# An encoder layer with convolution and dilated attention: modulation halves over three projections, and a new order inside the projection

## What was changed

The twelve halves are spread four each over the second, third and fourth projections: loaded at iterations 1, 5, 9, 13, multiplied at iterations 4, 8, 12, 16. The 16 casts of the first attention move to the second projection. In every projection VectorE does the sums of tile g-2 ahead of the x product of tile g; GpSimd does the roots of g-2 ahead of the shift of g, and the gain of g-2 ahead of the root of g+1; ScalarE squares x of g+1 ahead of the squares of Q and K of g-2 in all iterations, not in the first three alone. Some loads and small operations around the residual stage move by an iteration or two, x tiles of the residual are loaded four ahead instead of five, the first convolution transpose is issued ahead of the first loads of V, and at the start of the feed-forward part four weight loads and the x load of block 1 come ahead of the remaining weights, and the engines wait for less.

```diff
--- before.py
+++ after.py
@@ -34,7 +34,7 @@
 
 CONV_AT = (9, 13, 23, 29, 43, 49, 59, 63)
 
-MOMENTS_AT = (64, 66, 68, 70, 70, 73, 74, 74, 77)
+MOMENTS_AT = (64, 66, 68, 69, 71, 73, 74)
 
 X2AHEAD = 7
 
@@ -345,7 +345,7 @@
 
             def ada_half(h):
                 q.wait_ge(T.d_wah, 16 * (h + 1))
-                q.wait_ge(T.v_qkT, NT + h + 1)
+                q.wait_ge(T.v_qkT, NT * (h // 4 + 1) + h % 4 * 4 + 1)
                 for kk in range(8):
                     i = mm(pp[0:NB, 5, 0:256], sc[:, kk, :], wah[:, kk, :], kk == 0, kk == 7)
                 i.then_inc(T.p_adh, 1)
@@ -383,8 +383,8 @@
                     for kk in range(8):
                         i = mm(pp[:, bank, :], hT[:, kk, :], w_in_sb[col // 512][:, kk, :], kk == 0, kk == 7)
                     i.then_inc(T.p_in, 1)
-                    if name == "K" and NT + 2 <= g < NT + 14:
-                        ada_half(g - NT - 2)
+                    if name == "K" and g >= NT and g % 4 == 2:
+                        ada_half((g - NT) // 4)
 
             def s4(g):
                 q.wait_ge(T.g_qb, g + 1)
@@ -399,8 +399,8 @@
                     q.wait_ge(T.a_yT, g)
                 if g < NT:
                     q.wait_ge(T.v_ada, {1: 5}.get(g, 6) if g > 0 else 4)
-                if NT <= g <= NT + 12:
-                    q.wait_ge(T.v_adh, g - NT)
+                if g >= NT:
+                    q.wait_ge(T.v_adh, (g - NT + 3) // 4)
                 for c in range(8):
                     i = e.transpose(out=ptv(tbank(g))[:, c * 128:(c + 1) * 128], in_=qkbs[g % 2][:, c * 128:(c + 1) * 128],
                                     identity=ident[:])
@@ -761,13 +761,11 @@
                 for it in range(NT + 2):
                     if (1 if b == 0 else 2) <= it < NT + 1:
                         s2(b * NT + it - 1)
-                    if it + 1 < NT and (b == 0 or it > 0) and it < 3:
+                    if it + 1 < NT and (b == 0 or it > 0):
 
                         s1(b * NT + it + 1)
                     if 0 <= it - 2 < NT:
                         s3(b * NT + it - 2)
-                    if 3 <= it and it + 1 < NT:
-                        s1(b * NT + it + 1)
                 for un in range(8):
                     for t in range(10):
                         exp(b * 8 + un, t)
@@ -801,11 +799,11 @@
                 for n in range(2):
                     q.wait_ge(T.p_dn, (blk + 1) * NFF)
                     q.wait_ge(T.d_o[1], 16 * blk)
+                    stored(q, NB - 1, (4, 5))
                     e.activation(out=ot[1][:, n * 512:(n + 1) * 512], in_=pp[:, 2 + n, :],
                                  func=AF.Copy).then_inc(T.a_fc, 1)
 
             q.wait_ge(T.a_z, NB * 13)
-            stored(q, NB - 1, (4, 5))
             for J in range(NBLK * NFF):
                 blk, j = divmod(J, NFF)
                 q.wait_ge(T.p_gu, J + 1)
@@ -1041,15 +1039,16 @@
                     q.wait_ge(T.p_O, 2 * b * NT)
                 n = (b + 1) * NT
                 for it in range(NT + 2):
+                    if 0 <= it - 2 < NT:
+                        s3(b * NT + it - 2)
                     if (0 if b == 0 else 1) < it < NT:
                         s1(b * NT + it)
                     if 0 <= it - 2 < NT:
-                        s3(b * NT + it - 2)
                         scale_k(b * NT + it - 2)
                     if b == 0 and it in (4, 5):
                         ada(it)
-                    if b == 1 and 4 <= it < 16:
-                        ada_half(it - 4)
+                    if b > 0 and it % 4 == 0 and it > 0:
+                        ada_half(4 * b + it // 4 - 5)
                     if 0 <= it - 3 < NT:
                         s4(b * NT + it - 3)
                     if 0 <= it - 2 < NT:
@@ -1093,12 +1092,11 @@
                     moments(b, i)
                 for i in range(NT):
                     residual(b, i)
-                    if b + 1 < NB and i in (9, 12):
-                        s1((b + 1) * NT + (i - 9) // 3)
+                    if b + 1 < NB and i in (10, 13):
+                        s1((b + 1) * NT + (i - 10) // 3)
                     if b + 1 == NB and i in (3, 5):
                         prologue(0, (i - 3) // 2)
 
-            a3_over(q, NB - 1)
             q.wait_ge(T.a_z, NB * 13)
 
             def empty(blk):
@@ -1106,6 +1104,7 @@
                     q.wait_ge(T.p_dn, (blk + 1) * NFF)
                     q.wait_ge(T.d_gateF, 16 * (blk // 8 + 1))
                     q.wait_ge(T.d_o[0], 16 * blk)
+                    stored(q, NB - 1, (4,))
                     e.tensor_tensor(out=ot[0][:, n * 512:(n + 1) * 512], in0=pp[:, n, :],
                                     in1=gateF[:, n * 512:(n + 1) * 512], op=ALU.mult).then_inc(T.v_fm, 1)
 
@@ -1148,8 +1147,7 @@
 
             def load_ada_half(h):
                 q.wait_ge(T.p_adh, h)
-                if h == 0:
-                    q.wait_ge(T.a_yc, NT)
+                q.wait_ge(T.a_yc, NT * (h // 4 + 1))
                 c0 = 3 * D + 256 * h
                 e.dma_start(out=wah[:], in_=w_ada[:, c0:c0 + 256].rearrange("(k p) n -> p k n", p=128)
                             ).then_inc(T.d_wah, 16)
@@ -1251,6 +1249,8 @@
                 if b == 0:
                     root(0)
                 for it in range(NT + 2):
+                    if 0 <= it - 2 < NT:
+                        roots(b * NT + it - 2)
                     if (0 if b == 0 else 2) <= it < NT:
                         shift(b * NT + it)
                     if it == 1:
@@ -1262,14 +1262,12 @@
                     if b == 0 and it == 1:
                         load_taps()
                     if 0 <= it - 2 < NT:
-                        roots(b * NT + it - 2)
+                        gain(b * NT + it - 2)
                     if (0 if b == 0 else 1) <= it and it + 1 < NT:
                         root(b * NT + it + 1)
-                    if 0 <= it - 2 < NT:
-                        gain(b * NT + it - 2)
-                    if b == 1 and 3 <= it < 15:
-                        load_ada_half(it - 3)
-                    if b > 1 and it >= 2:
+                    if b > 0 and it % 4 == 1 and it < 16:
+                        load_ada_half(4 * b + it // 4 - 4)
+                    if b > 0 and it >= 2:
 
                         precast(16 * (b - 1) + it - 2)
                     if b == 0 and it >= 10:
@@ -1279,10 +1277,6 @@
                 e.memset(UT[:, :, 15:16], 0.0).then_inc(T.g_halo, 1)
                 e.memset(UT[:, :, 144:145], 0.0).then_inc(T.g_halo, 1)
                 a1_over(q, b)
-                if b == 0:
-                    for m in range(16):
-                        q.wait_ge(T.p_pv, 4 * m + 4)
-                        precast(m)
                 group(b, 0)
                 for i in range(3):
                     z(b, i)
@@ -1293,12 +1287,12 @@
                     affine(b, i)
                     if i == 4:
                         group(b, 3)
-                    if b + 1 < NB and i == 9:
+                    if b + 1 < NB and i == 12:
                         root((b + 1) * NT)
-                    if b + 1 < NB and i == 11:
+                    if b + 1 < NB and i == 13:
                         root((b + 1) * NT + 1)
-                    if b + 1 < NB and i in (12, 15):
-                        shift((b + 1) * NT + (i - 12) // 3)
+                    if b + 1 < NB and i >= 14:
+                        shift((b + 1) * NT + i - 14)
                     if b + 1 == NB and i in (6, 8):
                         prologue(0, (i - 6) // 2)
 
@@ -1500,19 +1492,19 @@
                         store_v(b * NT + it - 2)
                     if b == 0 and it in (4, 5):
                         store_mod(it)
-                    if b == 1 and 3 <= it < 15:
-                        bias_half(it - 3)
-                    if b == 1 and 4 <= it < 16:
-                        store_mod_half(it - 4)
+                    if b > 0 and it % 4 == 2 and it < 16:
+                        bias_half(4 * b + it // 4 - 4)
+                    if b > 0 and it % 4 == 0 and it > 0:
+                        store_mod_half(4 * b + it // 4 - 5)
                     if b == 0 and 10 <= it < 14:
                         store_w_in((3, 4, 1, 0)[it - 10])
                 q.wait_ge(T.v_t1, (b + 1) * NT)
                 q.wait_ge(T.g_hb, (b + 1) * NT)
                 load_E(b, 0)
                 load_E(b, 1)
+                transpose_u(b, 0)
                 v_places_free(q, b)
                 load_V(b, 0)
-                transpose_u(b, 0)
                 q.wait_ge(T.g_qb, (b + 1) * NT)
                 e.dma_start(out=bdw[:], in_=b_dw[0:1, :].partition_broadcast(128)).then_inc(T.d_bdw, 16)
                 load_V(b, 1)
@@ -1556,26 +1548,24 @@
                     load_mod(0, 1)
                     load_w("g", 1)
                     load_w("u", 1)
-                    load_w("g", 3)
                 for i in range(NT):
                     store_x1(b * NT + i)
```

(26 more changed lines are left out.)

## The program it belongs to

```python
mod = jax.nn.silu(c) @ w_ada[l] + b_ada[l]
shift_m, scale_m, gate_m, shift_f, scale_f, gate_f = [
    m[:, None, :] for m in jnp.split(mod, N_MOD, axis=-1)]

h = _modulate(_rms_norm(x, g_mix[l]), shift_m, scale_m)      # h * (1 + scale) + shift
proj = h @ w_in[l]                                           # 1024 -> 2560
a, g, q, k, v = jnp.split(proj, split_at, axis=-1)           # 512 each
y_conv = _conv_module(a, g, w_dw[l], b_dw[l], g_conv_ln[l], b_conv_ln[l])
y_att = _dilated_attention(q, k, v, g_q[l], g_k[l]).astype(x.dtype)   # rms norm of q and k per head of 64
mix = jnp.concatenate([y_conv, y_att], axis=-1) @ w_out[l]
x = x + gate_m * mix

h = _modulate(_rms_norm(x, g_ffn[l]), shift_f, scale_f)
f = (jax.nn.silu(h @ w_gate[l]) * (h @ w_up[l])) @ w_down[l]  # 1024 -> 2816 -> 1024
x = x + gate_f * f
```

## Baseline

| what | value |
|---|---|
| time, median (lowest to highest) of 3 runs | 3597.48 us (3592.63 to 3968.52) |
| profiled execution: its own time, span | 3593.49 us, 3592.5 us |
| TensorE matmul busy | 3220.0 us (90%) |
| VectorE, ScalarE, GpSimd busy | 37%, 36%, 31% |
| mean granted TensorE clock, the 8 cores | 0.962 to 0.971 |
| chain that ended last: matmuls; loads of `wah` | 63%; 2% |
| TensorE busy of 50 us: at 550, 600, 650, 700 us (second projection) | 36.75, 28.71, 36.37, 34.32 us |
| the same at 1000, 1050, 1100 us (third projection) | 47.53, 45.71, 44.05 us |
| the same at 150, 200 us (first projection) | 37.88, 40.05 us |
| matmuls and transposes, 300 to 400 us (first attention) | 628 + 596 |
| the same, 1550 to 1650 us (fourth attention) | 682 + 650 |
| TensorE's waits, 1690 to 1800 us (start of the feed-forward part) | 9.1 us for `actT`, 4.4 us for `xt` |
| x tile loads, issue to landing, median: first, second, third, fourth projection | 3.9, 6.0, 5.0, 5.8 us |

### Its profile

How to read it: one execution, slowest core, us unless ns; L and a number is a source line. 1 busy time by engine, 2 the same in 40 slices (tenths; PEclk the granted TensorE clock), 3 DMA queues, 4 the chain that set the end, 5 groups by cost and what they waited for, 6 DMA issues and landing times.

```text
span 3592.5 us, 67975 instructions; the slowest of 8 cores (3563.6 to 3592.5 us)
## 1 busy us (share of the span) xinstructions
PE 3220.0 (90%) x25616; PEld 2127.3 (59%) x25616; DVE 1333.3 (37%) x2184; ACT 1284.0 (36%) x2191; POOL 1122.2 (31%) x855
## 2 busy tenths in 40 slices
PE   2877876788898879988899999999999999999998
PEld 0435532345344644454577777777777777777776
DVE  1565743346654565557322222222222222222221
ACT  1336632247444754477222222222222222222221
POOL 2551454421575056705121222212121221212121
PEclk7999997899999999999999999999999999999999
DMA  9448763344845565468711112111121112211110
GB/s 178 103 120 170 171 209 79 70 100 117 265 115 125 131 215 147 103 145 256 210 54 36 54 36 75 47 45 54 36 71 36 56 40 54 71 37 54 36 54 30
DMA packets 313105, 359.73 MB, mean 100 GB/s; under 512 B 202280, under 2 KB 257176, under 8 KB 308816
## 3 DMA queue, kind: packets, MB, share of 16 engines
q1 hardware_dynamic: 286928, 317.36, 31.5%
q0 software_dynamic: 25856, 38.02, 7.3%
HBM read 270.55 MB, written 117.01 MB: 108 GB/s over the span
## 4 chain that ended last, share of the span: by engine, by line
PE 64%; DMA 9%; DVE 9%; POOL 7%; issue 6%; ACT 3%; SPq 2%; DVEq 0%; POOLq 0%; another core or an unknown queue 0%; ACTq 0%
PE pp L334 63%; POOL s_small L1181 3%; DMA s_wah<-w_ada 2%; DVE s_t L891 2%; DMA s_xt<-x 2%; ACT s_PT L704 2%; POOL s_hb L1172 1%; DMA x1s<-s_xt 1%; DMA s_wa<-w_ada 1%; DVE s_cv L995 1%; DVE s_tq L928 1%; SPq L1475 1%; DMA s_UT<-s_Us 1%; DVE s_Us L911 1%; DVE s_o_sb L980 1%
## 5 line engine op out<-in xcount | busy, mean ns | idle before, releaser
L1116 DVE TENSOR_TENSOR s_actT<-pp,s_sgB 128x256 bf16<-128x256 f32 x704 | 295.7, 424 | 1265.2 <-ACT s_sgB L813 1206.8
L334 PE MATMUL pp<-s_h2T,s_wg 128*128 128x256 bf16 x5632 | 732.5, 273 | 4.4 <-DVE s_xt L1020 4.4
L334 PE MATMUL pp<-s_h2T,s_wu 128*128 128x256 bf16 x5632 | 732.0, 273 | 0.0
L334 PE MATMUL pp<-s_wd,s_actT 128*128 128x512 bf16 x2816 | 723.2, 379 | 9.1 <-DVE s_actT L1116 9.1
L813 ACT ACTIVATE s_sgB<-pp 128x256 f32<-128x256 f32 x704 | 269.6, 383 | 1275.5 <-PE pp L334 1171.1
L334 PEld LDWEIGHTS pp<-s_h2T,s_wg 128*128 128x128 bf16 x5632 | 552.1, 98 | 219.3 <-issue 5.4
L334 PE MATMUL pp<-s_w_in_sb,s_hT 128*128 128x512 bf16 x2560 | 597.4, 391 | 54.3 <-DVE s_qkb L920 47.7
L334 PEld LDWEIGHTS pp<-s_h2T,s_wu 128*128 128x128 bf16 x5632 | 552.3, 98 | 65.0
L334 PEld LDWEIGHTS pp<-s_w_in_sb,s_hT 128*128 128x128 bf16 x2560 | 250.4, 100 | 372.0 <-issue 111.6
L334 PEld LDWEIGHTS pp<-s_wd,s_actT 128*128 128x128 bf16 x2816 | 275.5, 98 | 192.8 <-issue 10.2
L1248 POOL TENSOR_TENSOR s_hbB<-s_t1B,s_modm 128x1024 bf16<-128x1024 f32 x64 | 150.3, 2348 | 736.3 <-DVE s_t1B L1030 736.3
(11 more groups left out here) (115 smaller groups left out, 3046.0 us busy)
## 6 DMA issues: line engine op xcount, KB each, us to landing
s_xt<-x SPq DMA_DIRECT2D x128, 512.0 KB, 6.9
x1s<-s_xt SPq DMA_DIRECT2D x64, 512.0 KB, 8.3
s_x1b<-x1s SPq DMA_DIRECT2D x32, 1024.0 KB, 6.2
out<-s_ot SPq DMA_DIRECT2D x64, 512.0 KB, 3.1
vscr<-s_v_sb SPq DMA_DIRECT2D x128, 192.0 KB
s_V<-vscr SPq DMA_DIRECT2D x32, 768.0 KB, 8.5
s_w_in_sb<-wib SPq DMA_DIRECT2D x12, 1024.0 KB, 8.9
s_V<-vscr SPq DMA_DIRECT2D x48, 192.0 KB, 4.4
```

Source lines behind the costliest of these rows:

```text
L334: return e.matmul(o, lhsT=l, rhs=r, start=st, stop=sp, skip_group_check=True)
L1116: e.tensor_tensor(out=actT[J % 5][:], in0=pp[:, 4 + J % 4, 256:512], in1=sgB[J % 2][:], op=ALU.mult).then_inc(T.v_act, 1)
```

## A guess before measuring

A ring of about 12.3 us a tile, with a second of 11.5 to 12.5 us, was to bound the projections. Terms -77, +8, +59, +12, -8, -9, -4 gave about -19 us: 3580 us, range 3525 to 3625 us.

## Timing with the edit

The edit cost 3.5% of the run time.

The changed kernel is slower: ratio 1.0346 to the kernel before, 95% interval 1.0322 to 1.0369 (median 3720.32 us, the profiled execution 3714.26 us with a span of 3713.2 us). Ratios compare fast executions only, without the slower ones in which the cores of one die ran at a lower clock. The forecast was 3580 us, with a range of 3525 to 3625 us.

The account below looks back on a forecast made before the run.

Parts of the forecast that it names:

- the ring from one K product over squares, sums, roots, shift, transposes and products to the next: Projections: shift of tile g waits for roots of g-2, which need that tile's K product; about 12.3 us a turn.
- The length of the ring: Projections: squares 0.60, sums 1.21, roots 0.2 + 2.93, shift 2.35, transposes 0.45, products 1.84 each, handovers 0.9: about 12.3 us.
- The second projection: Second projection: the wait for half loads goes, 11 x (12.4 - 19.4) = -77 us; its other tiles +8.
- The first projection: First projection: about six tiles now at 10.3 us lengthen, +12 us; later ones, with the taps' expansion, are at 12.3 already.
- Between the projections: Outside the projections: first attention without weight casts -8 us, feed-forward start with fewer waits -9, first convolution transpose earlier -4.
- The way to slower that it named: All four projections: x loads landing in over 7 us make the x-load ring 14 us, 1.5 us a tile more, near 3670 us.
- its chance of 0.05: Whole kernel: chance 0.05 given to a result slower by over 2%.
- largest terms stood 59 against 77 us: Projections: third and fourth lose 32 x 1.85 = +59 us; the second gains 11 x (12.4 - 19.4) = -77 us.
- its time without any ring, 3465 us: Whole kernel: if the rings did not bind, tiles would stay at 10.5 us and the time be near 3465 us.

## Review

### Why the prediction was wrong

**The main cause.** The changed kernel is 3.46% slower as most projection tiles take 14.8 or 15.9 us, where they took 10.5 us before in the third and fourth projections. GpSimd's shift of tile g stands behind the roots of tile g-2, and these need the K product of g-2, while TensorE transposes tile g ahead of the Q and K products of g-1. That closes a ring of one tile. With the orders of all three engines in the projection put back and all else as changed, the kernel took 0.9773 of the time before (interval 0.9749 to 0.9796, 3513.11 us); with that one swap on GpSimd made in the kernel before, it took 3706.68 us, against 3595.89 us without it.

**That there is a ring, and its members: right.** The prediction named the ring from one K product over squares, sums, roots, shift, transposes and products to the next, and the chain after shows these steps and no others.

**The length of the ring: the term that failed.** The prediction took 12.3 us a tile; in the changed kernel it came to 14.8 or 15.9 us, 15.4 us in the middle. By its sum the four projections would have taken 757 us together, from the first sums of the squares of Q and K to the last; they took 888.5 us, and these 132 us are nearly the whole miss of 140 us. The error has two parts.

The larger part is TensorE's clock, about 2.3 us. The prediction didn't price the waiting of TensorE for the shift: it took transposes at 0.45 and the Q and K products at 1.84 us each, from rows in which TensorE had hardly waited and the granted clock was 1.00. Behind most waits of 3.4 us the granted clock is 0.50 to 0.52 (1.2 GHz); transposes take 0.9 to 1.0 us, and Q and K together 4.8 to 5.9 us instead of 3.7. With 14 matmuls of 512 columns put into that gap 40 of 60 tiles took 13.0 us, with the clock at 1.00 over each; the five tiles of the changed kernel that took 13.1 us had it at 1.00 as well. The page "TensorE: Matmul & The Clock Gate" of the Trainium skill, section "HAM oscillation — how this bites in real kernels", describes a kernel that waits for a load in every tile and starts the next one cold each time. The trace agrees for most tiles, with 0.50 behind the wait, but not for all: behind one wait of 3.44 us the clock stayed at 1.00. The wait is in a ring, so slower products delay the next shift.

The smaller part is VectorE beside GpSimd, 0.8 us. The first step of the roots, 16 columns, was priced at 0.20 us, as it took in the kernel before. In the new order VectorE's x product (1.28 us, two SBUF inputs) starts 0.3 us ahead of this step, which then takes 1.02 us and ends with the x product. With VectorE's x product alone put back ahead of the sums the step took 0.20 us and the kernel 3648.3 us. Most tiles then took 13.6 to 14.0 us, 1.5 us less: 0.8 us from the step, and the rest as less of the ring ran at the low clock. The page "GPSIMD Engine Reference" of the Trainium skill, section "1. Specifications", says that GpSimd shares its SBUF interfaces with VectorE and contends with instructions of two SBUF inputs; the trace agrees, 1.02 against 0.20 us. The parts add up: with the x product put back ten tiles had the clock at 1.00 throughout and took 12.2 or 12.3 us, just what the prediction summed; 0.8 more is 13.1, as in the changed kernel's tiles at full clock, and 2.3 more is 15.4.

**A second ring that it did not name.** With GpSimd's shift alone put back ahead of the roots, the changed kernel took 3653.55 us, still 140 us more than with all three orders put back. By that run's chain VectorE's sums ahead of the x product close another ring: K product, squares, sums, x product, shift, roots, K scaled, next K product. From the second projection on, most of its tiles took 12.1 us, and those with the product of a modulation half 16.3 to 18.5 us. The swap on GpSimd is therefore enough for a slower kernel, but undoing it alone is not enough for a fast one.

**The second projection: right on its cause.** The prediction gave -77 us there, eleven tiles at 12.4 us that no longer wait for their load at 19.4. The wait for the load did go. With the orders of before the projection went from 259.5 to 162.9 us; in the changed kernel, with its longer ring, only to 225.9 us.

**The first projection: wrong for the same reason, and misread.** The prediction added 12 us, for about six tiles at 10.3 us, and held that tiles with the taps' expansion, at 12.3 us already, would not grow. Only four of its 15 tiles were under 12 us, at 9.5 to 11.4 us, and the mean was 12.4 us. They went to 14.8 and 15.9 us in the main; the projection grew by 33.0 us.

**Between the projections: close by luck.** It gave -21 us for the attention, the transpose of the convolution and the start of the feed-forward part, and the slowest cores show -19.4 us. The mean of the eight cores fell by 9.4 us only. The piece from the fourth projection to the first feed-forward product fell by 10.8 us, as forecast (-9). The first attention, given -8 us, fell by 3.6 us in the mean, and the second grew by 4.2 us. With the orders put back and the same edges, all the pieces together were 4.2 us under the kernel before on the slowest cores.

**The way to slower that it named: the wrong one.** It put a time near 3670 us on x loads that land late and hold up the squares of Q and K, another ring. With ScalarE's order put back alone, which opens that ring, the ratio was 1.0359 (1.0339 to 1.038), no better than 1.0346. The x loads landed in 3.7 to 3.8 us. The slower outcome came through the ring that the prediction had already counted, and its chance of 0.05 was too low for a sum whose largest terms stood 59 against 77 us and were both worked out from a period put together from nine pieces.

**What was left out.** The product of a modulation half shares its bank with the transposes of Q and K. In the kernel with the old orders and the spread halves this wait reached 3.3 us, and the third and fourth projections together grew by 19 us. The prediction has no term for it. That is part of why its time without any ring, 3465 us, was too low as well: its own terms give 3478 us (eleven tiles 8.9 us shorter, and -21), and 3513.11 us were measured.

How much each move at the edges gave by itself was not tried.

### What to carry to other kernels

Before two instructions in the queue of one engine change places, follow the chain from the one that is now first, through all engines, to see whether it comes back to the same queue one tile later: that loop's length is then the tile's length, whatever each engine's busy share is. Price the TensorE part of a ring with waits at the low clock too, as its own wait can lower it, and price small GpSimd steps with what VectorE will now run beside them. And when a change mixes a good part with a bad one, put the parts back both together and one by one: here the spread halves, with the moved casts and edges, gave 2.3%, which the orders hid, and no order put back alone brought it out.

### What was not expected of the hardware

Extra matmuls made a kernel faster: 14 matmuls of 512 columns a tile in TensorE's idle time took the changed kernel from 3714.26 to 3654.22 us. In the kernel with VectorE's x product back ahead of the sums an idle time of 2.6 us was followed by a granted clock of 0.50, which was back at 1.00 some 3 us later; in the changed kernel, behind idle times of 3.4 us, it took 3.4 us in one tile and 5.2 us in another. An idle time of the same length was not always followed by the fall: behind one of 3.44 us the clock stayed at 1.00. And a GpSimd instruction of 16 columns lasted until VectorE's x product of 1.28 us had ended, five times its own 0.20 us. It goes the other way too: in the kernel before, the x product took 2.04 us where GpSimd's gain ran as it started.

```profile
1065.20 1.27 POOL L1188 TENSOR_TENSOR s_qkb<-s_tq,s_gqb 128x512 bf16<-128x512 f32 x1 [1.23 <-DVE s_tq L928]
...
1065.51 2.04 DVE L891 SCALAR_TENSOR_TENSOR s_t<-s_xt,s_small,s_modm 128x1024 f32<-128x1024 f32 x1
```
